# Pass order, early transfers and the queue of the x rows in an 8-core decoder layer

**Trace summary.** One profiled execution on the slowest core, in us unless ns is written; L12 is line 12 of the kernel. 1 busy time (PEld: TensorE's weight loads), 2 busy tenths in 40 slices (PEclk: granted clock), 3 DMA queues, 4 the chain that ended last, 5 costly groups with the idle time before them and its releaser, 6 DMA issues.

```text
span 2607.3 us, 38878 instructions; the slowest of 8 cores (2561.6 to 2607.3 us)
## 1 busy us (share of the span) xinstructions
PE 2432.6 (93%) x13150; PEld 1118.3 (43%) x13150; DVE 1217.4 (47%) x2129; ACT 1016.5 (39%) x2161; POOL 196.5 (8%) x476
## 2 busy tenths in 40 slices
PE   5799969999989999989978999999999999999998
PEld 2344434444434444444434444444444444444443
DVE  3333233654455365536433456435645653654342
ACT  4121123553354264436422347425534633642111
POOL 2010000001001000100110100100010010000000
PEclk9899989999999999999989999999999999999999
DMA  9988797599775645735598564653665547457531
GB/s 187 232 164 196 178 275 225 130 275 242 136 260 179 225 178 193 253 112 202 202 221 251 180 229 151 227 196 135 242 226 193 181 162 260 152 172 249 185 142 54
DMA packets 94208, 512.10 MB, mean 196 GB/s; under 512 B 14160, under 2 KB 14576, under 8 KB 53632
## 3 DMA queue, kind: packets, MB, share of 16 engines
q1 hardware_dynamic: 86048, 460.70, 51.9%
q0 software_dynamic: 7248, 47.32, 11.8%
q10 hardware_dynamic: 720, 1.61, 0.2%
HBM read 487.80 MB, written 93.20 MB: 223 GB/s over the span
## 4 chain that ended last, share of the span: by engine, by line
PE 75%; DMA 14%; ACT 3%; DVE 3%; issue 3%; SPq 1%; POOL 0%; DVEq 0%; ACTq 0%; POOLq 0%
PE ps L638 39%; PE ps L679 19%; PE ps L760 6%; PE ps L738 4%; DMA x_mid<-xsb 3%; DMA ring<-scr_ff 2%; DMA xsb<-x_mid 2%; DMA xsb<-mem_prompt 2%; PE psT L798 2%; PE psT L620 1%; PE ps L650 1%; DMA arena<-swa_kT 1%; DMA xsb<-x_prompt 1%; DMA ring<-w_ff 1%; PE ps L775 1%
## 5 line engine op out<-in xcount | busy, mean ns | idle before, releaser
L638 PE MATMUL ps<-xF,ring 128*128 128x512 bf16 x5280 | 1213.9, 383 | 11.8 <-DMA ring<-scr_ff 7.9
L638 PEld LDWEIGHTS ps<-xF,ring 128*128 128x128 bf16 x5280 | 504.3, 98 | 617.1 <-issue 60.0
L679 PE MATMUL ps<-ring,gT 128*128 128x512 bf16 x2640 | 610.3, 385 | 1.9 <-DMA ring<-scr_ff 1.7
L1282 DVE SCALAR_TENSOR_TENSOR tb<-tb,ps 128x512 f32<-128x512 f32 x352 | 241.0, 685 | 473.0 <-ACT tb L1023 472.5
L1023 ACT ACTIVATE tb<-ps 128x512 f32<-128x512 f32 x352 | 209.6, 596 | 547.8 <-PE ps L638 540.6
L679 PEld LDWEIGHTS ps<-ring,gT 128*128 128x128 bf16 x2640 | 255.1, 99 | 303.6 <-issue 25.2
L1287 DVE TENSOR_TENSOR gT<-tb,ps 128x512 bf16<-128x512 f32 x330 | 226.9, 687 | 188.1 <-PE ps L638 165.2
L1003 ACT ACTIVATE junk<-ps 128x1024 bf16<-128x1024 f32 (+1 forms) x99 | 101.1, 1021 | 395.3 <-PE ps L679 328.2
L1579 POOL TENSOR_SCALAR stat<-stat 128x1 f32<-128x1 f32 (+1 forms) x200 | 44.5, 223 | 2059.8 <-ACT junk L984 1091.0
L1096 ACT ACTIVATE arena<-ps,ust 128x256 bf16<-128x256 f32 (+1 forms) x384 | 175.5, 468 | 31.1 <-DVE ust L1361 31.0
L1253 DVE TENSOR_TENSOR xF<-psT,cs 128x1024 bf16<-128x1024 bf16 x60 | 73.4, 1224 | 209.4 <-PE psT L620 209.2
(11 more groups left out here) (193 smaller groups left out, 1663.0 us busy)
## 6 DMA issues: line engine op xcount, KB each, us to landing
ring<-scr_ff SPq DMA_DIRECT2D x238, 1024.0 KB, 8.1
xsb<-x_mid SPq DMA_DIRECT2D x96, 512.0 KB, 5.8
xsb<-x_prompt SPq DMA_DIRECT2D x64, 512.0 KB, 6.3
x_mid<-xsb SPq DMA_DIRECT2D x48, 512.0 KB, 7.8
wmix<-scr_mi SPq DMA_DIRECT2D x18, 1024.0 KB, 10.1
wmix<-scr_mo SPq DMA_DIRECT2D x18, 1024.0 KB, 9.4
ring<-w_ff POOLq DMA_DIRECT2D x17, 1024.0 KB, 15.3
scr_ff<-ring SPq DMA_DIRECT2D x17, 1024.0 KB, 31.2
```

The costliest lines, as they stand in the source:

```text
L638: m = pe.matmul(ps[:, k, :], lhsT=w[:, kc, c0:c0 + 128], rhs=x[:, kc, :], start=kc == 0, stop=kc == 7)
L679: m = pe.matmul(ps[0:pn, pk + half, :], lhsT=lt, rhs=out_piece(n)[:, fc % 4, half * 512:(half + 1) * 512], start=fc == 0, stop=fc == NFC - 1)
L1282: i = dve.scalar_tensor_tensor(out=t, in0=t, scalar=1.0, in1=ps[:, banks_at.get(("g",) + key, 0), :], op0=ALU.add, op1=ALU.mult)
```

**Starting point.**

- time, median of 3 runs: 2620.97 us (2611.95 to 2761.49)
- profiled execution: 2608.84 us
- span of its slowest core (core 5); of all cores: 2607.3 us; 2561.6 to 2607.3 us
- PE (TensorE) busy: 2432.6 us, 93%
- DVE, ACT, POOL busy: 47%, 39%, 8%
- HBM read, written: 487.80 MB, 93.20 MB
- chain that ended last, by engine: PE 75%, DMA 14%, ACT 3%, DVE 3%, issue 3%

**Reference program.**

```python
x = x + 0.5 * post1(SwiGLU1(pre1(x)))
x = x + postm(W_out @ concat[sliding-window attention | memory attention | RG-LRU](prem(x)))
x = x + 0.5 * post2(SwiGLU2(pre2(x)))
# SwiGLU: gate, up = split(x @ w_in); (silu(gate) * up) @ w_out;  D_MODEL = 1024, D_FF = 2816
# pre and post are RMS norms; the memory's keys and values are rms_norm(mem_prompt) @ w_mem_kv
```

**Change tried.**

1. The passes of the first feed-forward (tiles 2 to 7) come first, those of the second after them. The mixer stream keeps its stretch.
2. The first six ring pieces are no longer copied from the ring to scratch; they are cast a second time from `w_ff`, HBM to HBM, at points late in the first pass, and the ring loads that reuse their buffers no longer wait for a copy.
3. The memory branch starts 5 chunks later in the first pass, and its weights, two of the post gains and the mixer's weights are asked for later. The casts to `scr_ff[1]` are spread from pass 1 to pass 6 instead of from pass 0 to pass 3.
4. The loads of x rows of the main stream are issued by ScalarE on its own DMA queue, with their own semaphores and the waits that SyncE had for them; the third and later post loads of a pass stand two quarter-points later. Stores and the mixer's loads stay on SyncE.
5. The transposes of the attention weights stand one point later in each unit.

```diff
-PASSES = [(0, [0, 1], True), (0, [2], False), (0, [3], False), (0, [4], False), (1, [0], False), (0, [5], False),
-          (1, [1], False), (0, [6], False), (1, [2], False), (0, [7], False), (1, [3], False), (1, [4], False),
+PASSES = [(0, [0, 1], True), (0, [2], False), (0, [3], False), (0, [4], False), (0, [5], False), (0, [6], False),
+          (0, [7], False), (1, [0], False), (1, [1], False), (1, [2], False), (1, [3], False), (1, [4], False),
           (1, [5], False), (1, [6], False), (1, [7], True)]
+
+NLATE = 6
...
-            put((p, "g", 0, 17) if s == 0 else (p, "g", 0, 19) if s == 1 else (p, "o", 0, 3) if s == 2 else (p, "o", s - 2, 3), "load", job)
+            put((p, "g", 0, 17) if s == 0 else (p, "g", 0, 19) if s == 1 else (p, "o", 1, 1) if s == 2 else (p, "o", s - 1, 1), "load", job)
...
-        put((0, "u", 0, 8 + k), "mem", k)
+        put((0, "u", 0, 13 + k), "mem", k)
...
-            if ph == 2 and 0 <= u - 1 < 12:
+            if ph == 3 and 0 <= u - 1 < 12:
                 ptr(t, u - 1)
...
+        def load_x(job):
+            k = xs_of[job]
+            prev = xs_prev[job]
+            if prev is not None:
+                if prev[0] == "pre":
+                    xn_done.wait_ge(act, prev)
+                else:
+                    y_out[k].wait_ge(act, prev)
+            _, g, ti, s = job
+            if g in (1, 2):
+                before = ("post", g - 1, ti, s)
+                y_out[xs_of[before]].wait_ge(act, before)
+            x_sig(job).then_inc(act.dma_start(out=xs(job)[0:rows(ti)], in_=src_rows(job)), job, 16)
...
-            if p == 0 and kind == "g" and a == 0 and b in (8, 10, 12):
-                i = (b - 8) // 2
+            if kind == "g" and a == 0 and (p, b) in ((0, 12), (1, 3), (1, 6)):
+                i = ((0, 12), (1, 3), (1, 6)).index((p, b))
                 c_in[3 + i].then_inc(act.dma_start(out=gpost[i][:], in_=g_post[i].partition_broadcast(128)), "gpost", 16)
...
-                scr_in[0][(n - NRING) % NPIECE].wait_ge(pool, "st")
+                if n - NRING >= NLATE:
+                    scr_in[0][n - NRING].wait_ge(pool, "st")
...
-        first = [n for n, pt in enumerate(PTS) if pt[0] == 0 and pt[1] == "o" and pt[2] == 5][0]
-        end = [n for n, pt in enumerate(PTS) if pt[0] == 3 and pt[1] == "g" and pt[3] == 18][0]
+        first = [n for n, pt in enumerate(PTS) if pt[0] == 1 and pt[1] == "g" and pt[3] == 4][0]
+        end = [n for n, pt in enumerate(PTS) if pt[0] == 6 and pt[1] == "g" and pt[3] == 10][0]
...
-                elif b == 9:
+                elif b == 13:
                     mkv_in.then_inc(pool.dma_start(out=wmix[:, 0:4096], in_=w_mkv), "mkv", 16)
-                elif b == 14:
+                elif b == 17:
...
+            if (p == 0 and kind == "g" and a == 0 and b in (19, 21)) or (p == 0 and kind == "o" and b == 1 and a < 4):
+                k = (b - 19) // 2 if kind == "g" else 2 + a
+                scr_in[0][k].then_inc(pool.dma_start(out=scr_ff[0][k], in_=w_ff[0][k]), "st", 16)
...
                 for m in first_at.get(n, ()):
-                    keep_piece(m)
+                    if m >= NLATE:
+                        keep_piece(m)
...
-                if ev[0] == "load":
-                    load_x(ev[1])
-                elif ev[0] == "store":
+                if ev[0] == "store":
```

More of the change, by code:

```diff
@@ L358, in emit @@
     x_in = [sig("x_in%d" % i) for i in range(7)]
+    xa_in = [sig("xa_in%d" % i) for i in range(5)]
     y_out = [sig("y_out%d" % i) for i in range(6)]
@@ L471, in dst_rows, with x_sig @@
         return x_mid[g][ti * NT + s * 128:ti * NT + s * 128 + rows(ti), :]
+    act_loads = {ev[1] for evs in AT for ev in evs if ev[0] == "load"}
+    def x_sig(job):
+        return xa_in[xs_of[job]] if job in act_loads else x_in[xs_of[job]]
     def is_sec(job):
@@ L981, in sq @@
             pn = 128 if g == 3 else rows(ti)
-            x_in[xs_of[job]].wait_ge(act, job)
+            x_sig(job).wait_ge(act, job)
             wait_junk()
@@ L1216, in act_program @@
             main(p, kind, a, b)
-            if p == 0 and kind == "g" and a == 0 and b in (8, 10, 12):
-                i = (b - 8) // 2
+            if kind == "g" and a == 0 and (p, b) in ((0, 12), (1, 3), (1, 6)):
+                i = ((0, 12), (1, 3), (1, 6)).index((p, b))
                 c_in[3 + i].then_inc(act.dma_start(out=gpost[i][:], in_=g_post[i].partition_broadcast(128)), "gpost", 16)
             for ev in AT[n]:
-                if ev[0] == "sq":
+                if ev[0] == "load":
+                    load_x(ev[1])
+                elif ev[0] == "sq":
                     sq(ev[1])
@@ L1272, in add @@
             ytmp_done.wait_ge(dve, job)
-            x_in[xs_of[job]].wait_ge(dve, job)
+            x_sig(job).wait_ge(dve, job)
             i = dve.tensor_tensor(out=xs(job)[0:pn], in0=xs(job)[0:pn], in1=t[0:pn], op=ALU.add)
@@ L1663, in pool_program @@
                     load_piece(3 + b)
-                elif b == 9:
+                elif b == 13:
                     mkv_in.then_inc(pool.dma_start(out=wmix[:, 0:4096], in_=w_mkv), "mkv", 16)
-                elif b == 14:
+                elif b == 17:
                     c_in[0].then_inc(pool.dma_start(out=wbd[:], in_=w_bd.rearrange("p (g c f) -> p g c f", g=2, c=2)), "wbd", 16)
                     wmix_in[2].then_inc(pool.dma_start(out=wmix[:, 8192:12288], in_=w_mi[2]), "first", 16)
-                elif b in (16, 18):
-                    k = b // 2 - 8
+                elif b in (18, 20):
+                    k = b // 2 - 9
                     mi_scr[k].then_inc(pool.dma_start(out=scr_mi[k], in_=w_mi[k]), "in", 16)
-            if p == 0 and kind == "o" and b == 0 and a in (1, 3):
-                mo_scr[a // 2].then_inc(pool.dma_start(out=scr_mo[a // 2], in_=w_mo[a // 2]), "in", 16)
+            if (p == 0 and kind == "g" and a == 0 and b in (19, 21)) or (p == 0 and kind == "o" and b == 1 and a < 4):
+                k = (b - 19) // 2 if kind == "g" else 2 + a
+                scr_in[0][k].then_inc(pool.dma_start(out=scr_ff[0][k], in_=w_ff[0][k]), "st", 16)
+            if p == 0 and kind == "o" and b == 0 and a in (5, 6):
+                mo_scr[a - 5].then_inc(pool.dma_start(out=scr_mo[a - 5], in_=w_mo[a - 5]), "in", 16)
             if n in cast_points:
```

**Estimate beforehand.** The prediction took TensorE to bound the kernel, with transfers holding it up in the first 360 us. Gains of 37 us less a 5 us charge made 32 us off 2621: 2589 us, between 2564 and 2622 us.

**Outcome.** The edit cost 0.65% of the run time.

| | before | after |
|---|---|---|
| time, median of 13 runs | 2613.78 us (2608.33 to 3029.25) | 2630.40 us (2621.78 to 3003.63) |
| profiled execution | 2608.84 us | 2628.96 us |
| span of the slowest core | 2607.3 us (core 5) | 2627.4 us (core 1) |
| HBM read | 487.80 MB | 500.39 MB |
| DMA in the chain that ended last | 14% | 12% |

The ratio is 1.0065, with a 95% interval of 1.0051 to 1.0079: the kernel became 17 us slower. The forecast was 32 us the other way, counted from 2621 us, the median of the three runs known then. The highest times are of executions in which the cores of one die had a lower granted clock; the ratio leaves them out.

A forecast was written before the change was run, and what follows sets the result against it.

The forecast's parts named there:

- Six copies taken out of the stretch from 60 to 130 us: Early first pass, DMA 99% busy: six copies and three other transfers leave, helping the 13 us memory-rows wait vanish.
- The memory's rows, asked for later, land in time: Rows asked for at 63.6 us took 47 us; asked for five chunks later, TensorE's 13.2 us wait vanishes: 13 us less.
- The mixer's first rows at the end of the first pass: These rows take 23.5 us and TensorE waits up to 19.9 us; fewer casts and a freer SyncE save 12 us.
- The clock: Both stalls, memory rows and mixer rows, leave the granted clock low; half of 7 and 9 us returns, 8 us.
- Thinner traffic up to pass 6: Up to pass 6, thinner traffic may give 4 us in small waits for the ring.
- ScalarE waiting for stores before its x loads: Store waits, 129.9 us on SyncE's queue, now partly in ScalarE's program, mostly in output points with slack: 5 us charged.
- the way to the other side: Half of the 130 us of store waits reaches TensorE through late exponentials: 65 us lost against 37 won, near 2649 us.
- The order of the passes: Over the passes, the new order by itself moves no matmul onto a wait and is worth nothing.

**Why the prediction was wrong.**

**The main cause of the slowdown is the second casts.** Casting the first six weight pieces again from f32, late in the first pass, instead of copying them from the ring, makes the kernel before 1.89% slower by itself (2666.3 us, ratio 1.0189). With the copies put back and all else as changed, the kernel takes 2594.1 us where the changed one takes 2630.4. In the changed kernel and in the one with the casts alone all eight cores have a wait of TensorE in the first pass's outputs, behind a late store of x (37.3 to 39.1 us with the casts alone, 14.6 to 19.3 us in the changed kernel), which no core of the kernel before or of the one with the copies back has.

The gain that hides part of it is the later transposes of the attention weights: alone they take the kernel before to a ratio of 0.9924, 20 us less. The product of the two ratios is 1.0112 against 1.0065 measured, so the remaining parts soften the second casts by about 12 us (3 to 21 by the intervals). Without second casts they are worth nothing that was measured: with the copies back the changed kernel is at 0.9935, the transposes alone at 0.9924, and the intervals overlap.

**Six copies taken out of the stretch from 60 to 130 us: the step that failed.** The prediction counted the copies as traffic removed and gave the casts that replace them no term, neither in the sum nor among what could go wrong. They are two to three times as dear. From the queues' shares of the changed kernel and of the one with the copies back a cast takes 8.6 us of all 16 DMA engines and a copy 2.8; from those of the kernel before, without and with the second casts, 4.5 us for a copy and 12.2 for a cast. The page of the kernel before already had a price, as an estimate: GpSimd's queue, which carries the casts, took 11.8% of 2607.3 us for 47.32 MB, 6.5 us per MB, and SyncE's 51.9% for 460.70 MB, 2.9 us per MB. By this six casts of 1.05 MB take 41 us, by the differences 51 and 73. They were issued from 160 to 296 us, where before the change the DMA share was 0.84 (130 to 200 us) and 0.85 (200 to 360 us); by those, only 0.16 x 70 + 0.15 x 160 = 35 us were free up to 360 us. Asked for from 56 to 92 us instead, where the share had fallen to 0.73 and 19 us were free, they leave the time at 2627.8 us, with another late transfer, a load of x of 47.7 us. So both places tried were too full; whether a cast would be cheap in an emptier one is not shown.

**The memory's rows, asked for later, land in time, and a wait of 13 us vanishes.** It did vanish: the rows landed in 5.7 us for 48.3, and TensorE became busy for all 70 us from 60 to 130 us. Only four of the eight cores had had this wait, but they were the slowest. The second casts alone, which also take the copies away, remove it as well (TensorE busy for 69.6 us), and so does the later branch with the copies kept (70.0 us): either was enough. In the changed kernel a new wait of 17.0 us stands behind the same branch: it now writes its first result at 167 us among two second casts, asked for at 159.7 and 175.5 us, and ScalarE waits 22.7 us for that store before it makes the next gate, where it was 9.9 before. With copies instead the store lands in 8.5 us and the wait is 2.6 us. The mechanism was right, and the gain was there until the second casts took it.

**The mixer's first rows at the end of the first pass, 12 of 20 us.** The prediction expected this load to be faster with the other weights' casts gone from there and SyncE freed of the x loads. The load took 21.5 us for 23.5. TensorE's longest wait went from 19.9 to 15.1 us, but a second wait follows it, and together they are 22.8 us for 19.9 (on the eight cores 20.7 to 26.3 us for 16.1 to 26.6). The term was nothing. The casts that moved away were not what held the load: with them back at their old points it took 21.6 us and TensorE's longest wait was 16.9. What is left ahead of it is the ring's pieces in SyncE's queue, which the prediction had named; that they decide it is argued and was not run alone.

**The clock, 8 us back of 16 lost in two stalls.** It rose from 0.90 to 1.00 in the stretch from 60 to 130 us and fell from 1.00 to 0.85 in the next, behind a wait of TensorE both times that it was low; behind the other stall it is 0.91 from 360 to 500 us, where it was 0.98. Over the whole span of the slowest core it went from 0.979 to 0.973. A clock gain can be booked only when the idle time is gone, not when it moves. The Trainium skill, page "TensorE: Matmul & The Clock Gate", section "What's actually happening", has the clock set by how busy the array has been recently; these rows agree.

**Thinner traffic up to pass 6, 4 us.** The ring's waits did shrink, from 9.6 us (7.9 and 1.7) to 6.0, but the casts of the second feed-forward's weights, now spread to pass 6, met the mixer's weights at 862.8 us: 34.7 us to land and 19.2 us of wait. With those casts at their old points this wait is gone, but there are 8 us more of ring waits and 12 us more of waits in the first pass's outputs; the time was 2636.4 us. The prediction looked at what the spreading thins, not at what it newly meets.

**ScalarE waiting for stores before its x loads, 5 us; as the way to the other side, 65 us.** ScalarE did block, 31.4 us in one place, and TensorE waited 17.1 us there. But it is not a price of ScalarE's queue: with the loads back on SyncE, SyncE stood up to 59.5 us on a store's landing, TensorE waited 27.5 us at that place and the kernel took 2637.1 us. With the copies back and the loads on ScalarE that wait of TensorE was gone. The measured time is not this mechanism come true. The Trainium skill, page "DMA: Bandwidth & Descriptors", section "Issuing engines are not separate DMA queues", says that transfers run on the same 16 DMA engines and interleave, whichever engine starts them. These two runs agree, 2630.4 us with the loads on ScalarE's queue and 2637.1 on SyncE's, with overlapping intervals.

**The transposes of the attention weights had no term at all.** They share one PSUM bank (a buffer that TensorE writes) with the transposes of normed rows. ScalarE's copy that frees the bank stands at the fourth point of a unit of attention, the transposes stood at the third, and a transpose of normed rows placed between had to wait for the copy, 20.1 us in 7 times. One point later these waits are 0.9 us. The change's one gain shown by itself was a single line of its diff, and the prediction passed over its line in the list of TensorE's waits.

**The order of the passes, nothing.** It was never run alone. All parts together but the second casts and the transposes measure as nothing, which agrees, but gains and losses may cancel in there: 13 us were won at the memory branch and 18.5 us lost for the mixer's weights.

**What to carry to other kernels.**

A transfer that is replaced is not a transfer removed: price the new one in DMA-engine time, from its queue's share in the profile divided by its bytes, and set that against what the stretch has free, before the change is built. In a stretch as full as the ones here (0.84 and 0.85), ask of every transfer that is moved in which small one behind it, a store that frees a buffer or rows for a norm, is on TensorE's path. And give each hunk of a diff a row of the list of waits before summing: a one-line move of a shared PSUM bank's user was worth 20 us here, and all the rest of the change without the second casts nothing that was measured.

**What the runs showed of the hardware.**

- A cast from f32 to bf16, HBM to HBM on GpSimd's queue, cost 8.6 us of all 16 DMA engines per piece of 1 MB written in one pair of kernels and 12.2 in another; a copy of 1 MB of bf16 from SBUF to HBM on SyncE's queue cost 2.8 and 4.5 us. The cast reads twice the bytes (HBM read rose by 12.6 MB for six), which explains a factor of 1.5 in bytes moved; the rest of a factor of about three is left unexplained.
- The same packets take more engine time in another place: GpSimd's queue moved 7536 packets and 53.61 MB in 13.9% of 2627.4 us, and with part of the casts at earlier points in 14.9% of 2640.8 us.
- A full DMA share does not tell the rate: over the same 70 us 1.04 carried 158 GB/s with the casts and 1.02 carried 241 GB/s with the copies, counted by bytes written. Counted by bytes read the gap is smaller, 18.9 MB to 23.0.
- A load of x could take 47.7 us on its own queue, ScalarE's, among casts, where the median over the same kernel was 5.2 us: a queue of its own does not shield it.
